# Re-ordering the first mixer of a fused three-layer block: projection units in pairs, other work placed among them

## The reference, cut to the part that the change touches

256 tokens of width 1024, all in float32. The change acts in the first block's mixer, which has three parts fed by one projection of 2824 columns. Behind it stand the output projection, a feed-forward stage and two more layers, which stay as they were.

## Time and profile before

| | us |
|---|---|
| median of three runs | 1427.17 |
| profiled execution, its own time | 1427.2 |
| span of the profiled execution | 1425.4 |
| TensorE busy | 1385.4 (97%) |
| VectorE busy | 891.1 (63%) |
| ScalarE busy | 676.6 (47%) |
| share of TensorE in the chain that ended last | 91% |

### The profile page before, as it was taken

How to read it: one execution, slowest core, us unless ns; L and a number is a source line. 1 busy time by engine, 2 the same in 40 slices (tenths; PEclk the granted TensorE clock), 3 DMA queues, 4 the chain that set the end, 5 groups by cost and what they waited for, 6 DMA issues and landing times.

```text
span 1425.4 us, 21590 instructions
## 1 busy us (share of the span) xinstructions
PE 1385.4 (97%) x7799; PEld 1185.4 (83%) x7799; DVE 891.1 (63%) x1290; ACT 676.6 (47%) x1028; POOL 125.1 (9%) x221
## 2 busy tenths in 40 slices
PE   7998999999999999999999999999999999999997
PEld 6977899998788888988888887888878998788885
DVE  5775676666555557477745557555467987755455
ACT  4454554554444435477444443444445854344441
POOL 3233200000000001075100000000000001000000
PEclk9999999999999999999999999999999999999999
DMA  9441675554555555622556554755555524565550
GB/s 300 149 148 45 187 240 180 188 177 148 188 193 179 186 185 167 208 53 93 186 188 195 180 186 144 233 191 196 189 159 178 177 77 133 172 211 179 190 190 30
DMA packets 189918, 242.20 MB, mean 170 GB/s; under 512 B 7536, under 2 KB 171782, under 8 KB 189862
## 3 DMA queue, kind: packets, MB, share of 16 engines
q1 hardware_dynamic: 184320, 226.59, 49.4%
q0 software_dynamic: 5152, 13.72, 3.2%
q10 hardware_dynamic: 390, 1.13, 0.2%
HBM read 238.76 MB, written 1.07 MB: 168 GB/s over the span
## 4 chain that ended last, share of the span: by engine, by line
PE 91%; DVE 5%; ACT 2%; DMA 1%; issue 1%; POOL 0%; SPq 0%; DVEq 0%; ACTq 0%
PE ps L727 21%; PE ps L729 20%; PE ps L728 20%; PE ps L557 6%; PE ps L558 6%; PE ps L559 6%; PE ps L2405 1%; PE ps L846 1%; PE ps L1327 1%; DVE wlo L536 1%; PE ps L588 1%; PE ps L590 1%; PE ps L589 1%; PE ps L1338 1%; PE ps L703 1%; PE ps L1236 1%
## 5 line engine op out<-in xcount | busy, mean ns | idle before, releaser
L552 DVE TENSOR_TENSOR wlo<-raw,whi 128x1024 fp32r<-128x1024 f32 x270 | 323.4, 1224 | 129.7 <-ACT whi L544 129.7
L727 PE MATMUL ps<-whi,ahi 128*128 128x512 f32 x856 | 339.1, 396 | 7.3 <-DVE alo L717 5.7
L544 ACT ACTIVATE whi<-raw 128x1024 fp32r<-128x1024 f32 x270 | 277.3, 1055 | 127.1 <-PE ps L729 103.2
L729 PE MATMUL ps<-wlo,ahi 128*128 128x512 f32 x856 | 334.4, 391 | 0.0
L728 PE MATMUL ps<-whi,alo 128*128 128x512 f32 x856 | 333.6, 390 | 0.0
L536 DVE TENSOR_TENSOR wlo<-raw,whi 128x1024 fp32r<-128x1024 f32 x142 | 170.3, 1236 | 53.4 <-ACT whi L526 53.3
L727 PEld LDWEIGHTS ps<-whi,ahi 128*128 128x128 f32 x856 | 160.9, 188 | 40.7 <-DVE alo L717 7.1
L729 PEld LDWEIGHTS ps<-wlo,ahi 128*128 128x128 f32 x856 | 160.7, 188 | 34.2
L728 PEld LDWEIGHTS ps<-whi,alo 128*128 128x128 f32 x856 | 161.0, 188 | 31.8
L557 PE MATMUL ps<-ahi,whi 128*128 128x256 f32 x656 | 186.3, 284 | 0.2 <-ACT arena L2477 0.2
L558 PE MATMUL ps<-alo,whi 128*128 128x256 f32 x656 | 185.7, 283 | 0.0
(11 more groups left out here) (401 smaller groups left out, 1767.4 us busy)
## 6 DMA issues: line engine op xcount, KB each, us to landing
raw<-ffn_w_gate SPq DMA_DIRECT2D x88, 512.0 KB, 3.9
raw<-ffn_w_up SPq DMA_DIRECT2D x88, 512.0 KB, 4.7
raw<-ffn_w_down SPq DMA_DIRECT2D x88, 512.0 KB, 4.2
raw<-w_up SPq DMA_DIRECT2D x44, 512.0 KB, 4.5
raw<-w_in SPq DMA_DIRECT2D x11, 1024.0 KB, 6.0
raw<-w_down SPq DMA_DIRECT2D x22, 512.0 KB, 4.2
raw<-nsa_w_in SPq DMA_DIRECT2D x8, 1024.0 KB, 6.0
raw<-hgrn_w_in SPq DMA_DIRECT2D x16, 512.0 KB, 4.7
```

What stands on the lines that cost most here:

```text
L544: act.activation(split_half(w_slots(slot)[0], mode), raw_half(h), ACT.Copy).then_inc(hi_ready, 1)
L552: dve.tensor_tensor(lo, raw_half(h), hi.bitcast(F32), ALU.subtract).then_inc(lo_ready, 1)
L727: pe.matmul(dst, a_h, w_h, start=first, stop=False, skip_group_check=True)
L729: return pe.matmul(dst, a_h, w_l, start=False, stop=last, skip_group_check=True)
```

```diff
-KEEP = 3
+KEEP = 8
-        A_COLS = [1288 + 256 * n for n in range(4)] + [256, 512, 2312, 2568, 0, 768, 1024]
+        A_COLS = [(1288, 1544), (1800, 2056), 0, 256, 512, (768, 1024), (2312, 2568)]
-        PROJ_ORDER = {1: (1, 0), 5: (0, 1), 9: (0, 1)}
+        PROJ_ORDER = {1: (0, 1), 5: (0, 1), 9: (0, 1)}
...
         def pe_start(pe):
 
             pe.wait_ge(zeros_ready, 1)
-            pe_keep_clock(pe, 30)
+            pe_keep_clock(pe, 20)
             pe.wait_ge(ident_landed, 16)
-            for a in range(NT):
-                for h in range(2):
-                    pe_turn(pe, 0, a, h)
+            for h in range(2):
+                pe_turn(pe, 0, 0, h)
+            pe_keep_clock(pe, KEEP)
...
         def dve_start(dve):
...
             dve.memset(zeros[:, :], 0.0).then_inc(zeros_ready, 1)
-            for a in range(NT):
-                dve.wait_ge(x_landed[a], 16)
-                dve_stats(dve, 0, a)
-            for a in range(NT):
-                dve_apply(dve, 0, a)
+            spread_sum(0)
+            dve_apply(dve, 0, 0)
+            for h in range(2):
+                dve_split(dve, h)
+            for h in range(2):
+                dve_turned(dve, 0, 0, h)
+            spread_sum(1)
+            for h in range(2, 4):
+                dve_split(dve, h)
+            dve_apply(dve, 0, 1)
+            for h in range(2):
+                dve_turned(dve, 0, 1, h)
+            for h in range(4, HALF_SLOTS):
+                dve_split(dve, h)
...
         def pe_first(pe):
...
+            pe_first_pair(pe, base, EV_A, 0)
+            pe_params(pe)
+            pe_bias_rows(pe)
+            pe_unit_tokens(pe, base + 4, EV_A, 2, 0)
...
+            last.then_inc(gates_done, 1)
+            pe_unit_tokens(pe, base + 4, EV_A, 3, 1)
+            turn_qk(0)
+            pe_unit_channels(pe, base + 8, EV_A, 4)
...
+            pe_unit_channels(pe, base + 10, EV_A, 6)
+            pe_unit_channels(pe, base + 11, EV_A, 7)
+            turn_qk(1)
+            pe_unit_channels(pe, base + 12, EV_A, 8)
+            pe_unit_channels(pe, base + 13, EV_A, 9)
+            pe_unit_tokens(pe, base + 14, EV_A, 10, 0)
+            pe_unit_tokens(pe, base + 14, EV_A, 11, 1)
...
-            pe.wait_ge(evac_done, EV_A + 22)
-
-            pe_keep_clock(pe, 15, 3)
...
             pe.wait_ge(mqk_ready, 1)
...
-            pe.wait_ge(qk_ready, 2)
-            pe_keep_clock(pe, 10)
-            pe.wait_ge(pool_ready, 1)
...
+            def behind_first(pe):
+
+                pe.wait_ge(evac_done, EV_A + 11)
+                pe_unit_tokens(pe, base + 18, EV_A, 12, 0, bank=2)
+                numerators(pe)
+                pe.wait_ge(pool_ready, 1)
+                for c in range(2):
+                    last = pe.matmul(ps[:, 4, c * T:(c + 1) * T], pool_w[:, c, :], p_d[:, c, :], start=True, stop=True)
+                last.then_inc(pool_done, 1)
+
+            def behind_second(pe):
+                pe.wait_ge(evac_done, EV_A + 12)
+                pe_unit_tokens(pe, base + 18, EV_A, 13, 1, bank=3)
...
-                         (2, 0, 1), values, a_bufs, {1: numerators, 2: outputs_free})
...
+                         (2, 0, 1), values, a_bufs,
+                         {0: behind_first, 2: behind_second, 4: outputs_free, 10: turn_mixed})
...
             dve_attention(dve, 0, A_HEADS, lambda i: const("causal"), a_bufs,
-                          {2: normalise, 4: variance, 6: scale_heads})
...
+                          {0: behind_first, 2: behind_second, 4: lambda dve: splits(26, 2), 6: scale_heads,
+                           8: lambda dve: dve_mix(dve, 1, p_d, 0), 10: lambda dve: dve_mix(dve, 2, bank2(5), 2)})
...
-            for a in range(NT):
+            def load_x(a):
                 sp.dma_start(x_tok[:, a, :], io["x"][0, a * P:(a + 1) * P, :]).then_inc(x_landed[a], 16)
+
             sp.dma_start(consts[:, 0:N_FIRST], io["shape_constants"][:, 0:N_FIRST]).then_inc(ident_landed, 16)
+            load_x(0)
```

More of the change, by code:

```diff
@@ L216, in build_program @@
         at, conv_out = view(at, 4, T)
+        decay_at = at
+        assert at % 8 == 0
         at, decay = view(at, M_HEADS, 384)
@@ L575, in pe_half_channels @@
             pe_halves_channels(pe, h, [dst])
[L577 to L593, removed]
         def bank2(b):
@@ L761, in pe_project @@
                         last = pe_pair(pe, h, kh, a, ps[:, 4 + 2 * a + pair, :], i == 0, i == 1,
-                                       mixed if n == 5 and a == 0 and pair == 0 else None)
+                                       mixed if n != 9 and a == 0 and pair == 0 else None)
                         if a == 1:
@@ L1264, in pe_bias_rows, with act_square_sum, act_params @@
             pe.matmul(ps[0:N_HEADS, 7, 0:BIAS_COLS], table, hot, start=True, stop=True).then_inc(rows_done, 1)
+        def act_square_sum(act, a):
+            act.wait_ge(x_landed[a], 16)
+            act.activation(z_tok[:, a, :], x_tok[:, a, :], ACT.Square,
+                           accum_out=moments[:, a, 0:1]).then_inc(square_sum, 1)
         def act_start(act):
+            act.wait_ge(zeros_ready, 1)
+            act.activation(table_use[:, :], zeros[:, 0:1], ACT.Exp)
+            act_square_sum(act, 0)
+            for h in range(2):
+                act_split(act, h)
+            for h in range(2):
+                act_turned(act, 0, 0, h)
+            act_square_sum(act, 1)
+            for h in range(2, 4):
+                act_split(act, h)
+            for h in range(2):
+                act_turned(act, 0, 1, h)
+            act.dma_start(consts[:, N_FIRST:], io["shape_constants"][:, N_FIRST:]).then_inc(const_landed, 16)
+            for h in range(4, HALF_SLOTS):
+                act_split(act, h)
+        def act_params(act):
             act.wait_ge(par_turned, 1)
@@ L1511, in pe_unit_channels, with pe_unit_tokens @@
             pe_half_channels(pe, h, ps[:, u % 4, 0:T])
-        def pe_unit_tokens(pe, h, ev, u, a, norm=None, between=None):
-            if u >= 4:
-                pe.wait_ge(evac_done, ev + u - 3)
+        def pe_unit_tokens(pe, h, ev, u, a, norm=None, between=None, bank=None):
+            if bank is None:
+                bank = u % 4
+                if u >= 4:
+                    pe.wait_ge(evac_done, ev + u - 3)
             for kh in range(2):
@@ L1523, in pe_unit_tokens @@
                     between(pe)
-                last = pe_pair(pe, h + 2 * kh, kh, a, ps[:, u % 4, :], kh == 0, kh == 1)
+                last = pe_pair(pe, h + 2 * kh, kh, a, ps[:, bank, :], kh == 0, kh == 1)
                 if a == 1:
@@ L1537, in pe_first @@
         def pe_first(pe):
[L1538 to L1585, removed]
@@ L1586, in pe_first, with turn_qk @@
-            pe.wait_ge(evac_done, EV_A + 22)
-            pe_keep_clock(pe, 15, 3)
+            base = half0[0]
+            def turn_qk(m):
+                pe.wait_ge(qk_normed, m + 1)
+                pe.wait_ge(decay_arg if m else fabs_ready, 1)
+                for c in range(4):
+                    for a in range(NT):
+                        last = pe.transpose(ps[:, 4 + 2 * m + c // 2, (c % 2) * T + a * P:(c % 2) * T + (a + 1) * P],
+                                            z_qk[:, a, (4 * m + c) * P:(4 * m + c + 1) * P], ident)
+                last.then_inc(qk_turned, 1)
@@ new lines, in turn_gates @@
+            def turn_gates(row, at):
+                for a in range(NT):
+                    last = pe.transpose(ps[:, 6, at + 4 * a:at + 4 * a + 4], row[:, a * P:(a + 1) * P],
+                                        ident[0:M_HEADS, 0:M_HEADS])
+                return last
+            pe_first_pair(pe, base, EV_A, 0)
+            pe_params(pe)
+            pe_bias_rows(pe)
+            pe_unit_tokens(pe, base + 4, EV_A, 2, 0)
+            pe.wait_ge(gate_lo_ready, 1)
+            for k in range(KC):
+                last = three_pass(pe, ps[0:32 + M_HEADS, 5, 0:T], gate_hi[:, k, :], gate_lo[:, k, :],
+                                  ahi[:, k, :], alo[:, k, :], k == 0, k == KC - 1)
@@ new lines, in pe_first @@
+            last.then_inc(gates_done, 1)
+            pe_unit_tokens(pe, base + 4, EV_A, 3, 1)
+            turn_qk(0)
+            pe_unit_channels(pe, base + 8, EV_A, 4)
+            pe.wait_ge(mt_ready, 1)
+            turn_gates(u_g, 0).then_inc(ucols_turned, 1)
+            pe_unit_channels(pe, base + 9, EV_A, 5)
+            pe.wait_ge(ucols_read, 1)
+            for h in range(M_HEADS):
+                last = pe.matmul(ps[:, 7 - h // 2, (h % 2) * T:(h % 2 + 1) * T],
+                                 ident[0:M_HEADS, h:h + 1].to_broadcast([M_HEADS, P]), m_cum, start=True, stop=True)
@@ L1589, in pe_first @@
+            last.then_inc(mcum_spread, 1)
+            pe_unit_channels(pe, base + 10, EV_A, 6)
[5 more added lines that the diff above has]
+            pe_unit_tokens(pe, base + 14, EV_A, 11, 1)
             pe.wait_ge(mqk_ready, 1)
+            pe.wait_ge(qk_ready, 2)
```

(181 more changed lines are left out.)

288 lines of the change are left out of this document (75 added, 213 removed).

## The result

| | before | after |
|---|---|---|
| median | 1427.42 us (6 runs, 1427.12 to 1429.34) | 1422.61 us (6 runs, 1421.26 to 1423.84) |
| ratio, 95% interval | | 0.9964 (0.9951 to 0.9977) |
| profiled execution, its own time | 1427.2 | 1421.87 |
| its span | 1425.4 | 1420.1 |
| TensorE busy | 1385.4 | 1378.7 |

A forecast was written before the change was run, and what follows sets the result against it. TensorE was taken to bound the kernel, through the output projection's start. Gains of 4 + 2 + 10.8 + 3 us less 7 us of charges gave 12.8 us saved, so 1414.5 us, between 1408 and 1420 us.

The forecast's parts named there:

- What bounds the kernel and where the gain is made: Whole kernel: TensorE bounds it, busy 97% of the span; what counts is the output projection's start, at 129.14 us before.
- Start, 4 us: Projection's beginning: needing only tile 0, with weights in 512 KB pieces, the first unit starts some 4 us earlier.
- Pairs, about 2 us: Slab pairs in the projection: 512 moving columns make a pair 11.0 instead of 11.6 us; four save about 2 us.
- Gaps behind the last slab: After the last slab: zeros of 5.1 and 2.3 us and 3.4 us of idle can go, 10.8 us in all.
- in the attention: Attention: the last pair's matmuls fill perhaps 3 of 4.5 us idle; six splits there are charged 4 us for new waits.
- The middle, 3 us charged: Middle: TensorE may wait at each step of VectorE's tight chain (scaling, decay, taps, splits), a loss of 3 us.
- The other side, 1434 us: Units and attention: VectorE and ScalarE, with splits among chained small steps, hold them up 20 us; chance of slower 0.03.

## Why the prediction was wrong

The main cause: VectorE's program order in the middle of the projection. The new order of TensorE asks for two of VectorE's results, the gates' scans and the decay's argument, 11.2 and 13.7 us earlier than before. VectorE had them behind weight splits and behind a scaling that waits for GpSimd's power, and delivered them only 4.8 and 10.5 us earlier, so TensorE stopped for both. The stretch from the end of queries, keys and gates to the chunk scores, without the last pair of slabs, took 43.2 us instead of 33.2 us for equal work, 10.0 us more. With the same instructions of VectorE in another order there the kernel took 1417.05 us instead of 1422.71; with two late splits moved behind the attention's maxima as well it took 1414.14 us. Not tested is the other side of the same gap: the order of VectorE as it is, and TensorE's two turns placed later.

- **What bounds the kernel and where the gain is made: right.** The forecast said that only the output projection's start counts. It moved from 129.14 to 123.69 us, 5.45 us, and the span from 1425.4 to 1420.1 us.
- **Start, 4 us: too high.** The first unit (24 matmuls of 512 columns, in place of the first slab) started at 13.03 instead of 19.54 us, 6.5 us earlier, but TensorE stopped for 2.51 us half way through tile 0 for the low part of its fourth weight half (ScalarE waited 2.19 us for the load and began its copy at 16.17 us) and for 0.97 us ahead of tile 1. I had written that these should arrive in time, or nearly so; they did not. The first two slabs' work, with the small matmuls on parameters and bias rows, was done 3.0 us earlier, and about 0.6 us of that is the pair's pace, so the start gave some 2.4 us. With the second pair the gain was 3.5 us, where 4 us and the pace of two pairs, 1.2 us, were forecast.
- **Pairs, about 2 us: right by the pace.** 24 matmuls of 512 columns take 5.45 to 5.7 us, about 0.23 us each, where a slab's 48 of 256 took 5.84 (two slabs are 11.7 us, not 11.6).
- **Gaps behind the last slab (10.8 us) and in the attention (3 us filled, 4 us charged for new waits), together 9.8 us: right, even a little low.** With the last pair's work the stretch took 36.7 instead of 48.6 us, 11.9 us less, of which the pair's own pace is 0.6. The charge was fair: two late splits on ScalarE and VectorE led to a stop of 4.13 us, ended at 115.95 us; with them moved further back it fell to 0.7 us and the kernel took 1418.98 instead of 1422.71 us.
- **The middle, 3 us charged: this is the term that failed.** I named the chain (scaling, decay, taps, splits) and put 3 us on it without adding up its rows. It cost 10.0 us against before, and about 0.6 more against the pair's pace. Some 6.2 us of it are two stops and 3.7 us the lower clock behind them (24 matmuls in 5.3 instead of 3.0 us, 48 in 7.2 instead of 5.8). TensorE stood still for 4.32 us before the gate columns' turn and 1.86 us before the second turn of queries and keys. The rows to count it were in the profile of before: the splits (1.23 us each), the scans, and the power on GpSimd for 32 columns (L1875), where the changed kernel has two for 16 columns of 3.9 us each:

```profile
61.57 6.30 POOL L1875 TENSOR_TENSOR arena<-arena,consts 128x32 f32<-128x32 f32 x1 [6.98 <-DVE arena L1783]
```

- **The half clock behind the first stop is not the cause.** After that stop the granted clock was 0.60, and the next 24 matmuls took 5.3 instead of 3.0 us. Yet with 16 matmuls on zeros in the stop the kernel took 1422.21 us, 0.5 us less: what TensorE won it lost again in a new wait of 1.64 us for VectorE and at a lower clock behind that, and VectorE's next results came no earlier. With VectorE's gate block and scans put ahead of the scaling and two splits instead, it took 1418.91 us. The half clock behind the second stop, some 1.4 us by the time of the units there (7.2 us against 5.8 in that run), was not tested by itself.
- **The first better order was not the whole of it.** With gates and decay ahead, the second turn of queries and keys came 9.1 us earlier, but only 6.0 us were left at the output projection: the convolution's last tap, now behind the displaced splits and scaling, came 5.7 us earlier, and ScalarE and the chunk mixer followed it. I had expected 11 us and got 5.7. VectorE's load as such is not the limit: it was busy 38.6 of 46 us there, and 38.2 of the same 46 us before the change, when TensorE never stopped.
- **The other side, 1434 us: did not come about,** but its mechanism did, splits placed among chained small steps that hold up the units; it cost 10.0 us there instead of 20 in all.

## What to carry to other kernels

When work is moved into a stretch where TensorE had no gaps, write down, for each result that TensorE will wait for, when TensorE will now ask for it and when the other engine reaches it in its own program order, the waits of that engine for third engines included. Put what TensorE waits for next ahead of bulk work (weight splits) that is needed only some units later. A stop that a row puts down to one engine may come from another two links up the chain, and keeping the clock up in a stop gains little where the engine that is waited for sets the pace behind it too (here 0.5 us).

## What was not expected of the hardware

**VectorE and GpSimd hold each other up.** In the changed kernel an operation of the gate block on VectorE (L1846, 4x256 elements from two inputs in SBUF) took 2.11 us at 47.57 us, and the same operation took 0.41 us in the run with the gate block first. GpSimd's square ran at that time:

```profile
31.92 1.92 POOL L1944 TENSOR_TENSOR arena<-arena 128x1024 f32<-128x1024 f32 x1
...
46.76 2.64 POOL L1944 TENSOR_TENSOR arena<-arena 128x1024 f32<-128x1024 f32 x1 [7.53 <-ACT arena L1683]
```

The square itself took 1.92 us while VectorE was idle and 2.64 us here, where a split was running as it began, and 4.35 us in the run with gates and decay first. In that run the pool windows' first sum took 5.33 us where the changed kernel shows 1.10 us, and six taps of the convolution took 4.82 us, where six others, with GpSimd idle, took 2.71 us. The Trainium skill, page "SBUF — State Buffer", section "SBUF: two separate sides", calls the pair of ports that VectorE and GpSimd share an exclusive lock: a VectorE operation with two SBUF inputs and a GpSimd operation that reads SBUF hold it for the whole instruction, and the other blocks. By that rule, a delayed operation should end its own short time after the other engine's end, and the trace roughly agrees: the operation ended at 49.68 us, 0.28 us behind the square's end at 49.40, with 0.41 us as its own time. The kernel before had this overlap too, where a scan took 4.01 us beside GpSimd's square and its like 0.68 us, so it is not what the change added. No run here took GpSimd's work away, and what the overlaps cost of the 10.0 us was not measured by itself.

**The clock behind the start differs between executions of nearly the same program.** Up to there all the changed kernels have the same instructions. From 18 to 26 us the granted clock was 1.00 in the changed kernel's two profiles and in that of the run with both changes of order, and 0.79 in the four others. From the end of the stop in tile 0 to the first matmul of tile 1 it took 4.9 us in the first three and 6.5 us in the others. TensorE had stopped for 2.4 to 2.6 us just before, in all of them. The changed kernel's own six runs fall into two groups, 1421.3 to 1421.9 and 1423.4 to 1423.8 us, which would fit, but the only one with a trace is in the faster group. No row shows what decides it.
